# First norm over all nine token tiles during the conditioning load, softplus steps behind the second z unit, and the last feed-forward group by token thirds

**Profile.** How to read it: one execution, slowest core, us unless ns; L and a number is a source line. 1 busy time by engine, 2 the same in 40 slices (tenths; PEclk the granted TensorE clock), 3 DMA queues, 4 the chain that set the end, 5 groups by cost and what they waited for, 6 DMA issues and landing times.

```text
span 2462.1 us, 36403 instructions
## 1 busy us (share of the span) xinstructions
PE 2303.4 (94%) x13771; PEld 2212.0 (90%) x13771; DVE 1240.7 (50%) x1953; ACT 619.0 (25%) x1005; POOL 109.2 (4%) x159
## 2 busy tenths in 40 slices
PE   5699999997999999979999897989999999999995
PEld 3599999996899999979999896889999999999994
DVE  3655545554566666555556545534333444433345
ACT  3332234332333233321211423221111111111111
POOL 1000000000111101001110000010000000000000
PEclk8799999998999999988999998999999999999996
DMA  6355423333555546633323343211111111111104
GB/s 241 88 166 176 134 73 91 96 102 113 162 164 187 180 160 192 211 98 118 99 71 107 105 147 116 89 52 44 43 48 46 43 43 43 43 43 51 43 26 154
DMA packets 312125, 258.76 MB, mean 105 GB/s; under 512 B 13075, under 2 KB 284890, under 8 KB 311041
## 3 DMA queue, kind: packets, MB, share of 16 engines
q1 hardware_dynamic: 255136, 202.33, 26.6%
q10 hardware_dynamic: 52800, 43.15, 5.5%
q0 software_dynamic: 4128, 12.47, 1.5%
HBM read 195.69 MB, written 62.21 MB: 105 GB/s over the span
## 4 chain that ended last, share of the span: by engine, by line
PE 50%; issue 43%; DVE 3%; DMA 1%; ACT 1%; POOL 1%; SPq 0%; ACTq 0%; POOLq 0%; DVEq 0%
PE PS L1016 28%; PE PS L1209 11%; PE PS L1191 3%; PE PS L1259 2%; PE PS L1185 1%; PE PS L1188 1%; DMA ada_w<-in_w_ada 1%; PE PS L1111 1%; PE PS L1175 1%; PE PS L1198 1%; PE PS L1046 1%; PE PS L1270 0%; DVE pool_s L1764 0%; DVE act_a_lo L1724 0%; PE PS L1065 0%
## 5 line engine op out<-in xcount | busy, mean ns | idle before, releaser
L1016 PE MATMUL PS<-act_a_hi,w_hi 128*128 128x384 f32 (+1 forms) x1320 | 438.8, 332 | 36.4 <-DVE act_a_lo L1724 14.9
L1405 DVE TENSOR_TENSOR w_lo<-w_raw,w_hi 128x1024 fp32r<-128x1024 f32 x156 | 196.3, 1258 | 484.5 <-ACT w_hi L650 482.7
L1016 PE MATMUL PS<-act_a_hi,w_lo 128*128 128x384 f32 (+1 forms) x1320 | 435.4, 330 | 0.0
L1016 PE MATMUL PS<-act_a_lo,w_hi 128*128 128x384 f32 (+1 forms) x1320 | 435.3, 330 | 0.0
L1351 PE MATMUL PS<-act_b_hi,w_lo 128*128 128x384 f32 (+1 forms) x1056 | 345.0, 327 | 0.0
L1351 PE MATMUL PS<-act_b_hi,w_hi 128*128 128x384 f32 (+1 forms) x1056 | 344.9, 327 | 0.0
L1351 PE MATMUL PS<-act_b_lo,w_hi 128*128 128x384 f32 (+1 forms) x1056 | 344.8, 326 | 0.0
L1016 PEld LDWEIGHTS PS<-act_a_hi,w_hi 128*128 128x128 f32 x1320 | 252.1, 191 | 38.8 <-DVE act_a_lo L1724 16.2
L650 ACT ACTIVATE w_hi<-w_raw 128x1024 fp32r<-128x1024 f32 x156 | 164.7, 1056 | 463.1 <-PE PS L1016 212.9
L1016 PEld LDWEIGHTS PS<-act_a_lo,w_hi 128*128 128x128 f32 x1320 | 252.2, 191 | 0.0
L1016 PEld LDWEIGHTS PS<-act_a_hi,w_lo 128*128 128x128 f32 x1320 | 251.7, 191 | 0.0
(11 more groups left out here) (270 smaller groups left out, 3393.8 us busy)
## 6 DMA issues: line engine op xcount, KB each, us to landing
w_raw<-in_w_in SPq DMA_DIRECT2D x64, 512.0 KB, 5.2
acs_in<-acs_c SPq DMA_DIRECT2D x36, 512.0 KB, 5.4
ada<-in_w_ada SPq DMA_DIRECT2D x16, 1024.0 KB, 7.3
gp_s<-gp ACTq DMA_DIRECT2D x24, 544.0 KB, 3.6
w_raw<-in_w_ffn_gate SPq DMA_DIRECT2D x22, 512.0 KB, 3.8
w_raw<-in_w_ffn_up SPq DMA_DIRECT2D x22, 512.0 KB, 3.8
w_raw<-in_w_ffn_down SPq DMA_DIRECT2D x22, 512.0 KB, 3.6
xs_in<-xs_c SPq DMA_DIRECT2D x36, 256.0 KB, 2.9
```

The lines of the kernel that those rows point to most:

```text
L1016: e = pe.matmul(PS[:, n, 0:w], wt[a], at_[b][:, o:o + w], start=(k == 0 and q == 0), stop=(k == len(steps) - 1 and q == 2))
L1405: dve.tensor_tensor(w_split[v][1][:, :], w_raw[v][:, :], w_split[v][0][:, :].bitcast(F32), ALU.subtract)\
```

**Starting point.**

| | before |
|---|---|
| runs, median (range), three runs | 2469.84 us (2467.03 to 2469.91) |
| profiled execution, its own time | 2463.8 us |
| its span, first to last instruction | 2462.1 us |
| busy: PE / PEld / DVE / ACT / POOL | 2303.4 / 2212.0 / 1240.7 / 619.0 / 109.2 us |
| mean granted TensorE clock | 0.96 of full speed |

**Reference program.**

```python
mod = silu(c) @ w_ada + b_ada                  # shift1, scale1, gate1, shift2, scale2, gate2
h = rmsnorm(x, norm1_w) * (1 + scale1) + shift1
u = h @ w_in                                   # [pool_in | z | xBC | dt | gate_a | gate_b]
dt = softplus(dt_raw + dt_bias)                # 32 heads
A = pool_mixer(pool_in)                        # windows 2/4/8/16
B = ssd_mixer(silu(z), silu(conv(xBC)), dt)    # chunked scan, grouped norm
merged = sigmoid(gate_a) * (A @ w_branch_a) + sigmoid(gate_b) * (B @ w_branch_b)
x = x + gate1 * (merged @ w_out)
h2 = rmsnorm(x, norm2_w) * (1 + scale2) + shift2
x = x + gate2 * ((silu(h2 @ w_ffn_gate) * (h2 @ w_ffn_up)) @ w_ffn_down)
y = rmsnorm(x, final_norm_w)
```

**Modification.** Four things are rearranged; nothing that is computed changes.

- All nine tiles have buffers of their own, are loaded from ScalarE's queue at once, and are normed and transposed between the pairs of slabs of `ada_w`. The small vectors, but for the two c vectors, go from SP's queue to POOL's.
- VectorE runs the slab sums of z units 0 and 1, and the splits for units 2 and 3, ahead of the softplus steps; the transposes of dt come behind z unit 1. In the loop, ScalarE splits unit u + 2 behind the stores of unit u.
- The last group is unrolled. Its second product and its split go by thirds, its second down weight has buffers of its own (`wl`), and its down matmuls run third by third.
- The final norm runs three tiles at a time between the down matmuls of the next third; the residual tiles and `final_w` are loaded as soon as the last up unit is through, into nine buffers; `fx` and `fo` have three.

```diff
@@ SP
-            vecs = [(rows_vec[88:96, :], vec(A["c_prompt"][0])), (rows_vec[96:104, :], vec(A["c_sample"][0])),
...
-            for dst, src in vecs:
-                sp.dma_start(dst, src).then_inc(vec_in, 16)
+            for s_, c_ in enumerate(("c_prompt", "c_sample")):
+                sp.dma_start(rows_c[s_ * KT:(s_ + 1) * KT, :], A[c_][0].rearrange("(t c) -> t c", c=P)).then_inc(c_in, 16)
...
-            for t in range(3, 6):
-                sp.dma_start(xin[t][:, :], x_p[t * P:(t + 1) * P, :]).then_inc(n1.landed[t // 3], 16)
...
-            sp.wait_ge(mm["ffn"], FFN_SUBS)
-            sp.dma_start(final_w[:, :, :], A["final_norm_w"].rearrange("(f c) -> f c", c=P).partition_broadcast(P))\
-              .then_inc(fw_in, 16)
...
+            sp.wait_ge(mm["ffn"], FFN_SUBS - 24)
+            for t in range(NCH):
+                L = CH if t < NCH - 1 else DEC
+                sp.dma_start(fr[t][0:L, :, :], x2_s[t][0:L, :].rearrange("t (f c) -> t f c", c=P))\
+                  .then_inc(n3.landed[t // 3], 16)
@@ ScalarE
-            for t in range(3):
-                act.dma_start(xin[t][:, :], x_p[t * P:(t + 1) * P, :]).then_inc(n1.landed[t // 3], 16)
+            for t in range(NCH):
+                L, src = (CH, x_p[t * P:(t + 1) * P, :]) if t < NCH - 1 else (DEC, x_s)
+                act.dma_start(xin[t][0:L, :], src).then_inc(n1.landed[t // 3], 16)
...
+            def z_out(u, v, dst):
+                act.wait_ge(mm_free["z"], u * 3 + 6)
+                act.dma_start(dst[:, 0:NCH - 1, :], zb[v][:, 0:SEQ].rearrange("p (c l) -> p c l", l=CH)).then_inc(z_store[v], 16)
+                act.dma_start(dst[:, NCH - 1, :], zb[v][:, SEQ:SEQ + CH]).then_inc(z_store[v], 16)
+                hi(u + 2, v, "z", u * 3 + 3)
@@ TensorE
+            for n in range(4):
+                for t in ((0, 1), (2, 3, 4, 5), (6, 7), (8,))[n]:
+                    norm1_turn(t)
...
+                for k in range(2 * n, 2 * n + 2):
+                    e = ada_rows_of(k)
...
+            full_unit("z", 1, 3, 1, act_a)
             pe.wait_ge(dt_copied, 3)
...
+            later_slab(0, 0)
+            full_unit("z", 2, 6, 0, act_a)
+            later_slab(1, 1)
...
+            def last_down(s_):
+                n, f = divmod(s_, KT)
+                (o, w), v, m = SUBS[n], f // 4, f % 4
+                pe.wait_ge(mm_free["ffn"], FFN_DVE - 23 + s_)
...
+            for s_ in range(3 * KT):
+                if s_ % KT == 0:
+                    pe.wait_ge(f_lo, 2 * FG + s_ // KT)
+                last_down(s_)
+                if s_ >= KT and s_ % KT in (1, 3, 5):
+                    turn_back(3 * (s_ // KT - 1) + s_ % KT // 2)
+            for t in range(6, NCH):
+                turn_back(t)
@@ VectorE
+            def later_sums(u, v):
+                dve.wait_ge(ada_in[v], (u - v) * 8 + 16)
+                dve.wait_ge(mods_mm, u + 1)
+                sum_slab(u, v, ada[v])
+
+            for v in range(2):
+                later_sums(v, v)
+                lo(v + 2, v)
             dve.wait_ge(dt_tok, 1)
...
+            def norm3_step(t):
+                if t >= 2:
+                    norm3_scale(t - 2)
+                if t < NCH:
+                    norm3_add(t)
+                if 1 <= t <= NCH:
+                    norm3_variance(t - 1)
+
+            for s_ in range(3 * KT):
+                last_sum(s_)
+                if s_ >= KT and s_ % KT in (1, 3, 5):
+                    norm3_step(3 * (s_ // KT - 1) + s_ % KT // 2)
+            for t in range(6, NCH + 2):
+                norm3_step(t)
```

More of the change, by code:

```diff
@@ L80, in build @@
     small = keep("small", [P, 8])
+    n3_sq, n3_var, n3_rms = [keep(n, [P, NCH]) for n in ("n3_sq", "n3_var", "n3_rms")]
     conv_tail = keep("conv_tail", [P, 2, 3, CT])
@@ L313, in _ @@
                          win[:, :, COL_DT:COL_DT + HEADS]).then_inc(wdt_in, 16)
-            load_unit(0, 0, win[:, :, COL_Z:COL_Z + P], first=True)
-            for t in range(3, 6):
-                sp.dma_start(xin[t][:, :], x_p[t * P:(t + 1) * P, :]).then_inc(n1.landed[t // 3], 16)
[L317 to L321, removed]
+            for v in range(2):
+                load_unit(v, v, win[:, :, COL_Z + v * P:COL_Z + (v + 1) * P], first=True)
             sp.wait_ge(n1.turned, 6)
@@ L497, in _ @@
+            for k in range(3):
+                sp.wait_ge(out_sem[k], 48)
         @block.gpsimd
@@ L628, in norm2_tiles @@
                     powers(n2, t, v, L)
-            def norm3_tiles(tiles, L):
-                for t, v, i in tiles:
-                    powers(n3, t, v, L)
             pairs(norm2_tiles)
@@ L637, in _ @@
             pool.memset(acc[:, :, :], 0.0).then_inc(y_add, 1)
-            pairs(norm3_tiles)
+            for t in range(NCH):
+                L = CH if t < NCH - 1 else DEC
+                pool.wait_ge(n3.var, t + 1)
+                pool.tensor_tensor(n3_rms[0:L, t:t + 1], n3_var[0:L, t:t + 1], half[0:L, 0:1], ALU.pow).then_inc(n3.rms, 1)
             for sem, n in [(edge_store[0], 4), (edge_store[1], 4), (tails_out, 2), (ptail_out, 2)]:
@@ L979, in _, with ffn_group @@
             f_part(1, 3)
-            with act.Fori(1, FG) as i:
+            def ffn_group(i, last):
                 u0, sub0, dve0 = i * 6 + (U_FFN - 2), i * 36 - 24, i * 30 - 24
@@ L1398, in _ @@
                 e.then_inc(n3.turned_in, 1)
+            for v in range(2):
+                unit_ready(U_END - 2 + v)
+            for s_ in range(3 * KT):
[6 more added lines that the diff above has]
+                turn_back(t)
         @block.vector
@@ L1940, in _, with ffn_group @@
             product(0, 1, 9)
-            with dve.Fori(1, FG) as i:
+            def ffn_group(i, last):
                 u0, sub0, dve0 = i * 6 + (U_FFN - 2), i * 36 - 24, i * 30 - 24
@@ L1954, in _ @@
                 lo(u0 + 6, 0)
-                product(i, 1, sub0 + 33)
-            f_low(FG - 1, 1)
-            lo(U_END - 1, 1)
-            dve.wait_ge(mm_free["ffn"], FFN_DVE - 24)
-            for v in range(2):
-                sums(v, FFN_SUBS - 24 + 12 * v)
-            def norm3_add(t, v, L=CH):
-                dve.wait_ge(n3.landed[v], (t - v) * 8 + 16)
+                if not last:
+                    product(i, 1, sub0 + 33)
+            with dve.Fori(1, FG - 1) as i:
+                ffn_group(i, False)
```

351 lines of the change are left out of this document (178 added, 173 removed).

**After the run.** Faster: a run takes 1.6% less time than it did.

The median goes from 2469.34 us (four runs, 2467.03 to 2469.91; the first three gave the 2469.84 of before) to 2429.33 us (four runs, 2428.20 to 2431.34): a ratio of 0.9841, with a 95% interval from 0.9824 to 0.9858. That is 40.0 us less, 1.6%. The forecast was 2420, a gain of 49.4, with a range from 2408 to 2434: the direction and the range hold, and 9 us of the gain are missing. The time is that of the first rival (2430). Both halves of that rival, the norm chain and the shared DMA, turn out to have a share in it, but not by the sum that gave its price.

What follows compares the result with a forecast made beforehand. TensorE, busy 94% of the span, was taken as the bound, so only its waits, low-clock stretches and transposes could be gained. Front 28.2 plus tail 21.2 made 49.4 us off the 2469.84 median: 2420, range 2408 to 2434.

Steps and rivals of the forecast that it cites:

- the first rival: Front: norm chain and shared DMA make the last slab rows late by 15.8 us; front gains 18, time 2430; chance 0.16.
- the shared DMA: Front: 2.88 MB of tiles loading beside `ada_w` move the last slabs by 6.7 us at 428 GB/s; 6 taken.
- E: Front: end of the last slab rows, 34.17 us before the change, expected near 40 after it.
- the 15.8: Front: upper bound in us on the last slab rows' delay, the tiles moving at 182 GB/s, the slowest full rate.
- From E on: Front, behind the last slab rows: 11.96 us to the first dt third, then 39.9 to z unit 2, 34.2 less.
- Softplus: Front: 11.2 us on VectorE cost nothing behind the splits of units 2 and 3; unit 4 ready some 4 us early.
- The third rival: Front: the softplus stays on the path, unit 4 waits for VectorE; up to 11.2 us return, time 2431; chance 0.06.
- The tail: From the end of the up matmuls to the end: 49.5 us against 70.7, a gain of 21.2, bounds 6 and 29.
- The loads of the tail: Tail: residual tiles and `final_w`, 5.0 MB, load in 11.7 us and some start-up; first scale due after 17; no cost.
- The clock: TensorE's granted clock was to be 1.00 from some 52 us on.
- The second rival: Tail: waits between groups drop TensorE to 1.2 GHz in the last two thirds; gain 5.7 us, time 2436; chance 0.13.
- the fourth rival: z loop: late splits stall TensorE at each of 13 units from 3 on; at 4.2 us each, time 2475; chance 0.03.

Runs made afterwards that it cites:

- the run with late loads: The run with late tiles, with loads of tiles 3 to 8 issued on SP behind the slabs and z unit 0's split weight: 2422.97 us, ratio 0.9818.
- the run with late tiles: Changed kernel, norm of tiles 3 to 8 moved out of the slabs' way on all engines, loads still beside the weight: 2425.02 us, ratio 0.9825.

**Why the prediction was right, and where it was not.**

- **E.** This is the step that failed. The prediction had it "near 40" and let the norm fit between the pairs of slabs: 13.6 us of TensorE in 21 us of landing, "It fits, and lateness is inside the 15.8". Measured 50.95, 16.8 behind the 34.17 of the earlier trace rows, a little beyond its bound. The sum of busy time was no proof that the tiles fit, since a tile can't be turned before it lands, and tiles landed in groups at 24.07 and 34.88, with copies queued behind the wait for the next group and slab rows queued behind the turns. The price of a turn was wrong as well: from one to the next it is 2.72 us here (1.94 and a wait of 0.78), not 1.94, because the granted clock is 0.50 from 24 to 40 us, and one pair of slab rows takes 3.64 at 39.33 and 1.92 at 49.03. In the 16.1 us between the last tiles' landing and E the low clock makes up some 3 us, an estimate by those rows. The DMA term itself was well sized: 6.7 us worked out, 6 taken; with the chain out of the way E is 41.86, 7.7 above before, and with the loads out of the way too it is back at 34.62. So of the 16.8 us, 9.1 are the norm chain and 7.7 the shared DMA; the landing of the last slab, 7.5 later, says the same.
- **The shared DMA.** Moving 2.4 MB (four tiles of 512 KB and the sample's 256 KB) from ScalarE's queue to a place behind the slabs made E 7.2 us earlier. The Trainium skill ("DMA: Bandwidth & Descriptors", Issuing engines are not separate DMA queues) says that DMAs run on the same 16 DMA engines and interleave, whichever engine started them. The runs agree.
- **The first rival** (2430, chance 0.16) is what came: E late by the full bound. It named both halves, the norm chain and the DMA; it was in the text with the right reason ("a late tile holds the slab rows behind it") and too small a chance, because the evidence against it, the 428 GB/s of the earlier trace rows, spoke only of the DMA half. That its number came is luck: the 15.8 is 2.88 MB at 182 GB/s, a rate that didn't occur (the slabs came 7.5 later), and the chain, more than half of what happened, had no price of its own. The forecast's own range ended at 2428; that 2429.33 still lies in the stated one rests on the rivals.
- **From E on.** 11.96 to the first dt third was expected, 12.76 came (the columns took 5.44 at a mean granted clock of 0.67, 4.71 in the earlier trace rows). From there to z unit 2 the forecast was 39.9, measured 39.0. The sum of matmuls at the rows' durations held, and the one hole is the 5.96 us that stood there before.
- **Softplus.** Hidden, as forecast: its chain lies on VectorE from 105.10, and the split of unit 4 ends at 123.72 (122.50 + 1.22), 4.5 us ahead of unit 4 at 128.2 (102.72 + 2 × 12.73); "some 4 us" had been said. The third rival fell. The run with the chain ahead of the slab sums shows what its place is worth: 23 us, twice the 11.2 of the chain itself, since the sums and TensorE's wait for them come behind it.
- **The tail.** 49.5 forecast, 50.2 measured: TensorE to 2399.2 (19.8 against 20.0), then VectorE to the variance of tile 7 at 2421.7 (22.5 against 22.4), the end of the last scale at 2426.1 (4.4 against 3.6), the store 3.5. The 22.5 agree in part by luck. VectorE is busy for 20.31 of them, so its work was sized 2 us too long, and waits that the sum didn't have fill the rest: 0.61 ahead of the add of tile 6, twice 0.72 ahead of a scale. At the end stand 0.72 and 1.07, of which one, at 0.66, had been counted.

```profile
2399.20:2421.70 22.50, 14.28 (x94) 13.02 (x92) 20.31 (x36) 6.83 (x13) 3.28 (x6) 0.87 0.34 139
```

- **The loads of the tail** cost nothing, as forecast, but barely. Residual tiles and `final_w` were put at 11.7 us "and some start-up"; they took 17.0 (2379.6 to 2396.6), at 291 GB/s on the mean, and the first scale was due at 2396.6.
- **The clock.** The second rival fell: the granted clock is 1.00 to 2412.27, and the matmuls of the last third take 0.30 to 0.41 us. Its condition didn't come about, since TensorE had no waits between groups but one of 0.30: it ran ahead of VectorE and was through with the third in 10.6 us (2398.7 to 2409.3), not in the 12 to 14 that had been named as a sign. What many short waits would have done to the clock is not shown. The one long wait came behind the down products:

```profile
2412.27 4.51 PE L1404 MATMUL PS<-ident,acc 128*128 128x128 f32 x24 [3.00 <-DVE acc L2003]
```

  These transposes show a granted clock of 0.61, though the hole of 3 us at 2391.4 before the change had left it at 1.00. The Trainium skill ("TensorE: Matmul & The Clock Gate", HAM oscillation — how this bites in real kernels) describes a loop in which TensorE falls back to the low clock at each tile, behind a wait for DMA of some 3 to 5 us. Waits of that length stand nowhere between the down products here, so it doesn't speak for the rival. In the front the full clock came later than the 52 us that had been said: the granted clock is 0.50 from 58 to 67.5 us, into the first dt third, and 1.00 from 70 on.
- **Slower, by late splits** (the fourth rival): no wait of TensorE for `w_lo` shows anywhere between the first dt third and the last z unit. It fell.
- **The sum.** Front 28.2 forecast, 17.4 measured in the trace and alone in a run; tail 21.2 forecast, 20.5 in the trace and 21.3 alone. The miss of 9.4 us in the median is the front's 10.8; the other 1.4, by which the whole gained more than its two ends one by one, is within the noise.

**What to carry to other kernels.**

When work is put into the gaps between arrivals, compare it with the arrivals one by one, on every engine's list: a free total says nothing if a copy stands behind a wait for the next arrival, or the critical product behind the last piece of optional work. What isn't needed until later (here tiles 3 to 8, needed only from the second dt third on) should be behind the critical product in each engine's list and in the DMA queues too; at z unit 2 the lists alone gave 4.4 us (known to some 2 us), lists and queues with their order mended 14.9. And take two edits that hide each other's cost together: with the softplus ahead of the slab sums, the early tiles gained nothing.

**What the runs showed of the hardware.**

- An early issue is not an early landing when two queues load at once. The nine tiles left ScalarE's queue by 5.7 us, and the slabs were issued beside them on SP by 5.8; the second group of tiles, 1.5 MB, landed only at 24.07 and the third at 34.88, and the last slab at 38.2. The DMA issues of the first 60 us of after, for the earlier trace rows (KB each, median us to landing), show both stretched, the weight from 16.4 to 22.2, the tiles from 7.0 (five of them, behind the weight) to 15.0 (eight, beside it):

```profile
ada_w<-in_w_ada SPq DMA_DIRECT2D x8, 1024.0 KB, 22.2
xin<-in_x_prompt ACTq DMA_DIRECT2D x8, 512.0 KB, 15.0
```

- The issue of a load can hold the engine that issues it: one split weight of 512 KB behind 8 MB of slabs and the dt weight held SP for 21.07 us in the run with late loads, and whatever stood behind it in SP's list was issued only then. It isn't the kind of load: in the run with late tiles a token tile in the same place was held nearly as long. Moving three loads ahead of the dt weight and the split weight was enough to have them issued by 11.2.

```profile
15.00 18.84 SPq L316 DMA_DIRECT2D xin<-in_x_prompt  x1
```

- One and the same stretch of 2270 us in the middle of the kernel took between 2271 and 2278 us from one profiled execution to another. Among profiles taken on the same chip it agreed to 2 us (2276.5 to 2278.0 in four runs, 2273.5 to 2274.4 in four others), so a difference of a few microseconds between two profiles isn't a finding until the stretch that it is read from has been shown to differ.
